# Attention step: the sample rows' high and low halves held side by side as one set of weights in the output projection

### What is the reference?

```python
h = x * (1 + scale) + shift                # shift, scale, gate from silu(c) @ w_ada + b_ada
qa, ka, va, ga, qb, kb, vb, gb, qi, ki, wi = split(h @ w_in)        # 5192 columns
oa = sliding-window attention with sinks and relative bias          # group A
ob = attention over the top-k keys of an indexer, relative bias     # group B
mixed = concat([oa * silu(ga), ob * silu(gb)])                      # 1088 rows x 2048
y = mixed @ w_out                                                   # 2048 x 2048
out = LayerNorm(ALPHA * x + gate * y) * ln_g + ln_b
```

### What does the change do?

`h_hi` and `h_lo` stay where they are for the input projection. For the mixed rows, the same memory is laid out anew as `mixed`, with 17 blocks of 128 columns for each step of the contraction: eight high tiles, eight low tiles, and one block with the 64 high and the 64 low columns of the sample side by side. In the output projection the sample tile takes two matmuls a step: the joined block by `w_hi`, which puts the high product into bank rows 0 to 63 and the low one into rows 64 to 127, and the high half by `w_lo` into rows 0 to 63. VectorE then adds the two halves of the bank before the gate. The buffers that lie in the same memory move with it, the two spaces for softmax rows of 2176 columns become one of 4352, and the order of tiles changes in the last two head pairs of group B.

```diff
--- before.py
+++ after.py
@@ -102,7 +102,7 @@
 
     def order(self, hp):
 
-        return list(range(NTILE)) if self.a else [7, 4, 1, 6, 3, 2, 8, 5, 0] if hp < 6 else [2, 6, 8, 7, 1, 5, 4, 0, 3] if hp == 6 else [7, 3, 5, 4, 8, 2, 6, 1, 0]
+        return list(range(NTILE)) if self.a else [7, 4, 1, 6, 3, 2, 8, 5, 0] if hp < 6 else [3, 0, 7, 8, 5, 1, 4, 2, 6] if hp == 6 else [7, 8, 3, 5, 2, 4, 6, 1, 0]
 
     def span(self, t):
 
@@ -166,7 +166,7 @@
 
 
 P_COLS = 4096
-P_HI, P_LO, P_Q, P_END = 4096, 4096 + 2 * TOK, 4096 + 4 * TOK, 4096 + 5 * TOK
+P_MORE, P_Q, P_END = 4096, 4096 + 4 * TOK, 4096 + 5 * TOK
 
 
 def row_spaces(i):
@@ -175,9 +175,9 @@
         return [(0, P_COLS)]
     hp = ITEMS[i][1]
     if hp < 6:
-        return [(0, P_COLS), (P_HI, P_LO), (P_LO, P_Q)]
+        return [(0, P_COLS), (P_MORE, P_Q)]
     if hp == 6:
-        return [(0, P_COLS), (P_HI + TOK, P_LO), (P_LO + TOK, P_Q)]
+        return [(0, P_COLS), (P_MORE + 2 * TOK, P_Q)]
     return [(0 if i < NI - 2 else P_COLS // 2, P_COLS), (P_Q, P_END)]
 
 
@@ -265,6 +265,14 @@
     plain_hi = sb("h_hi_plain", [P, KT, TOK], where=s0)
     plain_lo = sb("h_lo_plain", [P, KT, TOK], where=s0)
     s0.close()
+    s01 = ExitStack()
+    mixed = sb("mixed_halves", [P, KT, 17, P], F32R, where=s01)
+    s01.close()
+    s02 = ExitStack()
+    mixed_plain = sb("mixed_plain", [P, KT, 17, P], where=s02)
+    s02.close()
     hh = sb("h_hi", [P, KT, TOK], F32R)
     hl = sb("h_lo", [P, KT, TOK], F32R)
     s00 = ExitStack()
@@ -366,11 +374,11 @@
     tabs = [[tabs_early[:, :], tabs_more], tabs_late]
     pT = [pT_early[:, :], pT_late]
 
-    gT = [[g_first, plain_hi[:, 8, :]], [g_first, kz_a[:, 0:TOK]]]
-    v_first = plain_hi[:, 10:12, :].rearrange("p k n -> p (k n)")
+    gT = [[g_first, plain_lo[:, 0, :]], [g_first, kz_a[:, 0:TOK]]]
+    v_first = plain_lo[:, 4:6, :].rearrange("p k n -> p (k n)")
     v_a = [v_first[:, 13 * HD * w:13 * HD * w + 13 * HD] for w in range(2)]
     v_sb = [[v.rearrange("p (b d) -> p b d", d=HD) for v in pair] for pair in (v_a, (v_early, v_late[:, :]))]
-    p_hi, p_lo = [x[:, 14:16, :].rearrange("p k n -> p (k n)") for x in (plain_hi, plain_lo)]
+    p_more = plain_lo[:, 12:16, :].rearrange("p k n -> p (k n)")
 
     s4 = ExitStack()
     y_first = sb("y_rows", [P, 5, D], where=s4)
@@ -388,13 +396,13 @@
     bnst = of_idx(5 * KT * 6).rearrange("p (t k n) -> p t k n", t=5, k=KT)
     lnag = of_idx(2)
 
-    lng, lnb = [plain_lo[:, :, P * i:P * i + P] for i in range(2)]
+    lng, lnb = [mixed_plain[:, :, 8 + i, :] for i in range(2)]
 
     def y_rows(g, i):
 
         if g == 0:
             return y_first[:, i, :].rearrange("p (k n) -> p k n", n=P)
-        return plain_hi[:, :, P * i:P * i + P]
+        return mixed_plain[:, :, i, :]
 
 
     x_loaded = count("x_loaded")
@@ -496,6 +504,7 @@
     y_read = count("y_read")
     res_loaded = count("res_loaded")
     y_added = count("y_added", 1)
+    y_half = count("y_half")
     gate_loaded = count("gate_loaded")
     ln_loaded = count("ln_loaded")
     ln_var = count("ln_var")
@@ -525,8 +534,14 @@
 
     def p_row(i, h, n):
         at = ROWS[2 * i + h][0]
-        rows, base = ((p_rows, 0) if at < P_HI else (p_hi, P_HI) if at < P_LO else (p_lo, P_LO) if at < P_Q else (q_early, P_Q))
+        rows, base = ((p_rows, 0) if at < P_MORE else (p_more, P_MORE) if at < P_Q else (q_early, P_Q))
         return rows[0:tile_rows(ITEMS[i][2]), at - base:at - base + n]
+    def mixed_hi(kt_, t):
+        return mixed[:, kt_, t, :] if t < NTILE - 1 else mixed[:, kt_, 16, 0:SAMPLE]
+    def mixed_lo(kt_, t):
+        return mixed[:, kt_, 8 + t, :] if t < NTILE - 1 else mixed[:, kt_, 16, SAMPLE:2 * SAMPLE]
 
     def row_of(ap, offset, n):
 
@@ -1018,7 +1033,7 @@
         def mix_halves(i):
             gi, hp, t = ITEMS[i]
             r, kt_ = tile_rows(t), hp + 8 * gi
-            hi, lo = hh[:, kt_, P * t:P * t + r], hl[:, kt_, P * t:P * t + r]
+            hi, lo = mixed_hi(kt_, t), mixed_lo(kt_, t)
             pool.wait_ge(gated.sem, gated.at(i + 1))
             if gi:
                 pool.tensor_copy(hi, mix[i % NMIX][:, 0:r]).then_inc(mix_hi.sem, 1)
@@ -1231,7 +1246,7 @@
                 dve.wait_ge(mix_lo.sem, mix_lo.at(i + 1 - NMIX))
             O, G = bank(6 + i % 2)[:, 0:r], gT[gi][(hp + 1) % 2][:, P * t:P * t + r]
             if gi == 0:
-                dve.tensor_tensor(hh[:, kt_, P * t:P * t + r], O, G, ALU.mult)
+                dve.tensor_tensor(mixed_hi(kt_, t), O, G, ALU.mult)
             dve.tensor_tensor(mix[i % NMIX][:, 0:r], O, G, ALU.mult).then_inc(gated.sem, 1)
 
         for step in range(STEPS):
@@ -1258,10 +1273,19 @@
             for i, t in enumerate(Y_GROUPS[g]):
                 r = tile_rows(t)
                 dve.wait_ge(y_done.sem, y_done.at(y_tile(g, n, i)))
-                Y = y_bank(g, n, i)[0:r].rearrange("p (k n) -> p k n", n=P)
+                Y = y_bank(g, n, i).rearrange("p (k n) -> p k n", n=P)
                 gate_ = gatec[0:r, t // 8, :].rearrange("p (k n) -> p k n", n=P)
-                dve.tensor_tensor(ytmp[0:r], Y, gate_, ALU.mult).then_inc(y_read.sem, 1)
-                dve.wait_ge(y_read.sem, y_read.at(y_tile(g, n, i)))
+                if r < P:
+                    dve.tensor_copy(ytmp[0:r], Y[r:P]).then_inc(y_half.sem, 1)
+                    dve.wait_ge(y_half.sem, y_half.at(2 * n + 1))
+                    dve.tensor_tensor(ytmp[0:r], Y[0:r], ytmp[0:r], ALU.add).then_inc(y_half.sem, 1)
+                    dve.wait_ge(y_half.sem, y_half.at(2 * n + 2))
+                    dve.tensor_tensor(ytmp[0:r], ytmp[0:r], gate_, ALU.mult).then_inc(y_read.sem, 1)
+                    dve.wait_ge(y_read.sem, y_read.at(y_tile(g, n, i)))
+                else:
+                    dve.tensor_tensor(ytmp, Y, gate_, ALU.mult).then_inc(y_read.sem, 1)
+                    dve.wait_ge(y_read.sem, y_read.at(y_tile(g, n, i)))
                 if i == 0:
 
                     dve.wait_ge(res_loaded.sem, res_loaded.at(16 * y_tile(g, n + 1, -1)))
@@ -1575,11 +1599,18 @@
                         if k == 0 and y_tile(g, n, i) > 8:
 
                             pe.wait_ge(y_read.sem, y_read.at(y_tile(g, n, i) - 8))
-                        tok = slice(P * t, P * t + r)
-                        Y = y_bank(g, n, i)[0:r]
-                        pe.matmul(Y, hh[:, k, tok], w_hi, start=(k == 0), stop=False)
-                        pe.matmul(Y, hh[:, k, tok], w_lo, start=False, stop=False)
-                        ins = pe.matmul(Y, hl[:, k, tok], w_hi, start=False, stop=(k == KT - 1))
+                        Y = y_bank(g, n, i)
+                        if r < P:
+                            if k == 0:
+                                pe.matmul(Y, mixed[:, k, 16, :], w_hi, start=True, stop=False)
+                            ins = pe.matmul(Y[0:r], mixed_hi(k, t), w_lo, start=False, stop=False)
+                            if k > 0:
+                                ins = pe.matmul(Y, mixed[:, k, 16, :], w_hi, start=False, stop=(k == KT - 1))
+                        else:
+                            pe.matmul(Y, mixed_hi(k, t), w_hi, start=(k == 0), stop=False)
+                            pe.matmul(Y, mixed_hi(k, t), w_lo, start=False, stop=False)
+                            ins = pe.matmul(Y, mixed_lo(k, t), w_hi, start=False, stop=(k == KT - 1))
                         if k == KT - 1:
                             ins.then_inc(y_done.sem, 1)
                     if k < KT - 1:
```

### What did one profiled run look like?

One profiled execution on the slowest core, in us unless ns is written; L12 is line 12 of the kernel. 1 busy time (PEld: TensorE's weight loads), 2 busy tenths in 40 slices (PEclk: granted clock), 3 DMA queues, 4 the chain that ended last, 5 costly groups with the idle time before them and its releaser, 6 DMA issues.

```text
span 2035.8 us, 36028 instructions
## 1 busy us (share of the span) xinstructions
PE 1901.1 (93%) x13207; PEld 1575.7 (77%) x13207; DVE 952.6 (47%) x2480; ACT 624.2 (31%) x1349; POOL 679.5 (33%) x850
## 2 busy tenths in 40 slices
PE   3999999999999999999999998989998899999992
PEld 0766787769999999999999996656665677778672
DVE  0333403467777788873000006977775022232726
ACT  0121233321111111111111117978886211112120
POOL 0122211012222222222222225866665434344741
PEclk7888899979999999999999999999998999999996
DMA  8666233112222322222222235431210333336463
GB/s 265 198 215 211 77 101 114 32 31 85 87 85 84 94 85 89 84 84 84 89 84 84 84 113 128 107 81 40 56 45 18 111 104 109 114 116 178 122 210 90
DMA packets 198321, 213.23 MB, mean 105 GB/s; under 512 B 22128, under 2 KB 145520, under 8 KB 197376
## 3 DMA queue, kind: packets, MB, share of 16 engines
q1 hardware_dynamic: 177648, 177.16, 30.6%
q10 hardware_dynamic: 19232, 30.30, 4.0%
q0 software_dynamic: 1328, 4.26, 0.7%
HBM read 181.31 MB, written 34.55 MB: 106 GB/s over the span
## 4 chain that ended last, share of the span: by engine, by line
issue 44%; PE 26%; POOL 17%; ACT 5%; DVE 4%; DMA 2%; POOLq 1%; SPq 0%; ACTq 0%; DVEq 0%
POOL w_lo L988 8%; POOL w_lo L1037 8%; PE psum L1538 4%; PE psum L1495 3%; PE psum L1517 3%; PE psum L1376 2%; PE psum L1378 2%; PE psum L1377 2%; ACT p_rows L883 2%; PE psum L1404 2%; PE psum L1336 2%; PE psum L1406 1%; PE psum L1405 1%; DMA ada_ring<-in_w_ada_dram 1%; PE psum L1359 1%
## 5 line engine op out<-in xcount | busy, mean ns | idle before, releaser
L1404 PE MATMUL psum<-h_hi,w_hi 128*128 128x364 f32 (+1 forms) x1728 | 577.9, 334 | 7.6 <-POOL w_lo L988 6.9
L1406 PE MATMUL psum<-h_lo,w_hi 128*128 128x364 f32 (+1 forms) x1728 | 567.7, 329 | 0.0
L1405 PE MATMUL psum<-h_hi,w_lo 128*128 128x364 f32 (+1 forms) x1728 | 566.0, 328 | 0.0
L988 POOL TENSOR_TENSOR w_lo<-w_raw,w_hi 128x512 fp32r<-128x512 f32 x144 | 185.3, 1287 | 708.3 <-ACT w_hi L742 708.0
L1404 PEld LDWEIGHTS psum<-h_hi,w_hi 128*128 128x128 f32 x1728 | 326.0, 189 | 45.4 <-issue 36.8
L1405 PEld LDWEIGHTS psum<-h_hi,w_lo 128*128 128x128 f32 x1728 | 326.1, 189 | 0.0
L1406 PEld LDWEIGHTS psum<-h_lo,w_hi 128*128 128x128 f32 x1728 | 325.7, 188 | 0.0
L1037 POOL TENSOR_TENSOR w_lo<-w_raw,w_hi 128x512 fp32r<-128x512 f32 x128 | 184.1, 1439 | 220.8 <-ACT w_hi L928 220.8
L742 ACT ACTIVATE w_hi<-w_raw 128x512 fp32r<-128x512 f32 x144 | 90.7, 631 | 480.7 <-PE psum L1406 453.9
L1580 PE MATMUL psum<-w_hi,h_hi 128*128 128x512 f32 x576 | 227.5, 395 | 10.7 <-POOL w_lo L1037 10.7
L1581 PE MATMUL psum<-w_lo,h_hi 128*128 128x512 f32 x576 | 225.8, 392 | 0.0
(11 more groups left out here) (208 smaller groups left out, 2604.5 us busy)
## 6 DMA issues: line engine op xcount, KB each, us to landing
w_raw<-in_w_in_dram SPq DMA_DIRECT2D x160, 256.0 KB, 2.8
ada_ring<-in_w_ada_dram SPq DMA_DIRECT2D x64, 512.0 KB, 5.0
w_raw<-in_w_out_dram SPq DMA_DIRECT2D x256, 128.0 KB, 2.9
z_transposed<-z_evacuated ACTq DMA_DIRECT2D x32, 544.0 KB, 2.7
stage<-in_w_ada_dram SPq DMA_DIRECT2D x32, 512.0 KB, 4.0
over_z_evacuated<-z_transposed SPq DMA_DIRECT2D x32, 272.0 KB, 4.3
x_block<-in_x_prompt_dram SPq DMA_DIRECT2D x4, 2048.0 KB, 8.5
q_transposed<-z_transposed SPq DMA_DIRECT2D x16, 272.0 KB, 5.0
```

The source lines that it names most:

```text
L988: pool.tensor_tensor(v(wlo), raw3[ch][:, :, 0:width], v(whi).bitcast(F32), ALU.subtract).then_inc(lo_ready.sem, 1)
L1404: pe.matmul(Z, w(whi), hh[:, kt_, a:b], start=(kt_ == 0), stop=False)
L1405: pe.matmul(Z, w(wlo), hh[:, kt_, a:b], start=False, stop=False)
L1406: ins = pe.matmul(Z, w(whi), hl[:, kt_, a:b], start=False, stop=(kt_ == KT - 1))
```

### How fast was the old version?

| what | value |
|---|---|
| median of 3 runs | 2037.24 us |
| profiled execution: its time / its span | 2037.48 us / 2035.8 us |
| TensorE matmul busy | 1901.1 us, 93% |
| VectorE / ScalarE / GpSimd busy | 952.6 / 624.2 / 679.5 us |
| output projection's matmuls, first start to last start | 1593 to 1999 us |

### What happened to the run time?

New time over old: 0.9891, so faster.

The changed kernel takes 2014.76 us (median of 4 runs, 2007.36 to 2015.49), the kernel before 2037.01 us over the same 4 rounds. The ratio is 0.9891, with a 95% interval of 0.9869 to 0.9912: 22.3 us less. The forecast was 2022.6 us with a range down to 2018.5: the direction held, the size did not. The profiled execution took 2015.11 us, with a span of 2013.4 us.

The account below looks back on a forecast made before the run. The prediction took TensorE to bound the output projection: 2037.2 us before, less 14.6 us for 64 matmuls, attention counted as zero, gave 2022.6 us, between 2018.5 and 2027 us 8 times in 10.

Parts of the forecast that it names:

- The pace of a matmul: In the output projection, TensorE-bound: 0.228 us a matmul by window counts; the 0.389 us of a single one overlaps with neighbours.
- both of its windows: Output projection, taken as inside the first group of tiles: 439 matmuls in 100 us and 351 in 80 us, full clock.
- 64 x 0.228 = 14.6 us: Output projection: sample tile goes from three matmuls to two in 4 blocks times 16 steps, saving 14.6 us.
- The extra work of VectorE is hidden, the tail stays: Output projection: two more VectorE operations in each of four blocks, some 5 us, hidden; the tail after the last matmul stays.
- The new order and places of the rows are worth 3 us either way; count zero: Attention: new order and places of rows move waits about, worth 3 us either way, counted as zero.

### Why the size was missed

The main cause of the measured 22.3 us is the one that the forecast named: 64 matmuls left the output projection. With the joined block undone alone the kernel took 2028.4 us, 13.6 more, and by the profiles the projection went from 406.4 to 390.35 us, 16.0 less. The second cause, the order of tiles in attention, was counted as zero; put alone into the kernel before it gave 5.1 us by medians (2036.3 to 2031.2) and 7.6 us by the profiles of its stage. That kernel and the one with the joined block undone differ in layout and places of the rows alone, and their medians are 2.9 us apart with overlapping ranges: medians here fix a cause to a few microseconds and no better.

**The pace of a matmul: right.** The forecast priced a matmul at 0.228 us, a count over a window, and not at its duration of 0.389 us. It took both of its windows for parts of the first group of tiles; the one from 1760 to 1840 us reaches some 27 us into the second group, at the same pace. The same 100 us of the first group of tiles with the joined block and with it undone:

```profile
1640.00:1740.00 100.00, 100.00 (x440) 80.66 (x439) 34.16 (x63) 20.01 (x32) 40.94 (x32) 1.00 0.44 123
```

```profile
1640.00:1740.00 100.00, 100.00 (x439) 77.36 (x438) 21.35 (x56) 18.33 (x29) 39.93 (x30) 1.00 0.41 115
```

440 and 439 matmuls: a set of 128 columns of weights runs as fast as one of 64, and GpSimd, 41 us busy of 100, keeps up. The Trainium skill, page "TensorE: Matmul & The Clock Gate", section "Wait — 56ns, not 53.3ns?", gives a start-to-start time of 215.7 ns for 512 columns in a warm array; these fp32r matmuls run at 227 ns.

**64 x 0.228 = 14.6 us: a little small.** Three profiles with three matmuls for the sample tile have a projection of 406.4, 408.35 and 407.7 us, three with the joined block 390.35, 390.75 and 390.1 us. The means differ by 17.1 us; between the kernel before and the changed one it is 16.0. So 1.4 to 2.5 us come on top of the matmuls removed. Up to 2.0 of the 2.5 can be the clock's, which was at half for 7.1 us of the projection on average with three matmuls and for 3.2 us with the joined block. It differed at two places. One is the entry: with the joined block the clock was at half for some 3 us there, in two of the three kernels with three matmuls for the first 5.5 us, and in the kernel before not at all, although TensorE had just stood still 3.1 us. In the changed kernel, in the one with the joined block undone, and in the kernel before:

```profile
1587.00:1591.00 4.00, 4.00 (x12) 3.10 (x11) 0.00 (x0) 0.00 (x0) 0.71 (x1) 0.57 0.61 173
1580.70:1586.20 5.50, 5.50 (x13) 4.21 (x14) 0.00 (x0) 0.00 (x0) 0.97 (x1) 0.50 0.49 143
1593.00:1597.00 4.00, 4.00 (x18) 3.14 (x19) 0.00 (x0) 0.33 (x1) 0.96 (x1) 1.00 0.54 171
```

The other is in the last block of columns. With three matmuls TensorE stood still there 2.5 to 3.6 us for `w_lo`, and the clock was at half for a stretch behind it; with the joined block the longest such wait was 1.7 to 1.8 us and the clock stayed. In the kernel before:

```profile
1963.00:1967.00 4.00, 1.81 (x7) 1.53 (x8) 0.00 (x0) 1.15 (x2) 2.51 (x2) 0.97 1.02 420
1967.00:1971.00 4.00, 4.00 (x12) 3.10 (x11) 0.00 (x0) 0.63 (x1) 0.77 (x1) 0.61 1.00 347
```

A clock of 0.61 over 4 us costs at most 1.6 us. Between the kernel before and the changed one the two places cancel, and their 1.4 us stay open. These windows come while 1 MB stores of finished rows keep the DMA engines full (share 1.0, 420 GB/s). Why the joined block meets those stores at a better moment was not tried.

**"The extra work of VectorE is hidden, the tail stays": right.** VectorE is busy 19 us more in the projection (124 to 143 us), where the forecast had some 5. The two added operations took 5.5 us in all; another 10 us came because adding the residual for the full tiles of the first group took 1457 ns an operation instead of 824, for a reason that was not looked into. In the window above TensorE was busy without a gap all the same. Behind the last matmul both kernels have 36.4 us.

**"The new order and places of the rows are worth 3 us either way; count zero": this step failed.** The last two head pairs of group B took 81.5 us before and 73.8 after. With the new order of tiles put alone into the kernel before they took 73.9; with the old order and old-style spaces put back into the changed kernel, 79.0; with the old order of the seventh pair alone, 84.1. The order decides it. The places of the rows change nothing within the new order (73.9 and 73.8 us). Within the old order the 81.5 and 79.0 us differ by them, but all of that can be the clock's (at most 6.9 us of the one and 3.5 us of the other); the 84.1 us mix the old order of one pair with the new one of the other. The forecast priced the waits by the idle time in the list of TensorE's waits (7.5 us for VectorE's gate, the longest 2.5 us), and 2.53 us is indeed all that TensorE stood still at the worst place. It did not price what follows: the clock at half for some 10 us. The profile before had it, a clock of 0.90 from 1490 to 1540 us and of 0.97 in the next 50 us, and it was read past.

The clock's share can be bounded. In the two head pairs of the kernel before it is 40.3 x 0.13 x 2 + 41.2 x 0.04 x 2 = 13.8 us at half, which costs at most 6.9 us; the new order has 0 to 1.7 us of it. Without that the four results are 74.6 us before, 75.5 and 76.7 us in the two kernels with the old order put back, and 73.8 us with the new order. So up to 6.9 of the 7.7 us are the clock's, and 0.8 us or more are waits alone. These are bounds, since TensorE is not always what the rest waits for there.

Why the old order makes the gap is open. Worked out from the kernel, in the step that scores the largest tile of the seventh pair (7, 1024 keys) TensorE has rows of 512 keys to transpose in the old order (tile 0 of the sixth pair and tile 2 of the seventh) and of 768 keys in the new one (tile 5 of the sixth). VectorE and ScalarE would have most to do while TensorE has less. But the waits of 1.35 and 2.53 us come one step later, behind the scores of tile 1, and no run followed the engines through these steps. A kernel with the old order and matmuls that fill the gap would separate clock from wait; all eight banks of the accumulator are in use there, and it was not tried.

The Trainium skill, same page, section "HAM oscillation — how this bites in real kernels", says that pauses between bursts of matmuls put the clock down and that what comes next starts slow. The traces agree in the seventh pair: every profile with a wait of 2.5 us (three of three) shows half clock behind it, none with waits of up to 1.54 us does (three of three). They give no safe length of a wait: with the 1.3 and 1.2 us at the first items of group B the clock fell in two profiles of six, and with the 3.1 us at the entry to the projection of the kernel before it did not fall.

**The range was too narrow at its lower end.** The gain was forecast as 14.6 us and measured as 22.3. By the profiles 1.4 us of the difference lie in the projection and 7.7 us in the last two head pairs, against 1.4 us lost to the clock ahead of them.

### What carries over to other kernels?

Price a matmul by the pace of a full window, never by its duration, and join two halves of a split operand into one set of weights where a tile fills half the array: the 64 matmuls saved were worth 14.6 us by the pace, and 13.6 to 17.1 us as measured. When a change touches the order of items, look at the granted clock in the windows of that stage as well as at the waits: a wait of 2.5 us can have 10 us at half clock behind it, which may cost up to 5 us more. Read a gain stage by stage from profiles of several variants, since the whole time of one kernel scatters by up to 12 us here, and parts that two kernels share differed by 5 us between profiles.

### What did the runs show of the hardware?

In the seventh head pair a wait of 2.5 us, with TensorE busy under 1.5 us of the four around it, had the clock at half behind it, though TensorE was busy for all of the 8 us that followed; a wait of 1.54 us had not. The stretch at half clock was some 10 us long in two profiles (0.87 over 40.3 and 40.5 us) and under 4 us in a third with the same wait (0.95 over 37.9 us).

The same waits need not do the same. Waits of 1.3 and 1.2 us, with TensorE busy 1.50 us of four, were followed by a clock of 1.00 in the kernel before and of 0.57 in the changed one, over the same work; and the wait of 3.1 us before the projection of the kernel before was followed by a full clock. A fall of the clock is thus a risk to be looked for in several profiles, and not a fixed price of a wait.

A matmul whose weights have only 64 columns costs TensorE as much as a full one: with the joined block 440 matmuls fitted into 100 us, with three matmuls for the sample tile 439.
